# Expert blocks of two sizes, dealt by count, in a two-block fp32 kernel

### Which function is being tuned?

```python
def swiglu(xb, wg, wu, wd):
    return (jax.nn.silu(xb @ wg) * (xb @ wu)) @ wd     # wg, wu 1024 x 512, wd 512 x 1024

def hier_moe(h, lp):                                   # h: 512 x 1024
    ...                                                # group, then top 2 of its 8 experts
    counts = jnp.bincount(flat_e, length=MOE_EXPERTS)
    ...
    yb = lax.map(expert_block, (xin, block_e)).reshape(n_rows, d)
    return jax.ops.segment_sum(yb[dest] * sw[:, None].astype(h.dtype), st, num_segments=t)
```

### What does the change do?

Block slots 0 and 1 keep experts 0 and 1. The other 30 experts are dealt by their row counts: those with more than 64 rows go to the odd slots (128 rows, split as before), the rest fill the even slots, and any over on either side go to what is left. The 15 even slots from 2 on hold 64 rows. Their weights are used as loaded, in native fp32, without high and low parts. The 64 rows stand twice in the gathered tile, once for each half of the columns, and each product is two matmuls that write the upper and the lower 64 partitions of a bank. Weights come in pieces of 1 MB into six slots; from slot 2 on their address comes from a register that holds the expert of the slot. Four pieces are loaded ahead of the router's end; the rest wait for the table of slots. The tiles `XGh`, `XGl`, `GT`, `GTh` and `GTl` exist once instead of twice.

```diff
+    def load(self, sp, end=None):
+        while self.loaded < (len(self.order) if end is None else end):
+            n = self.loaded
+            before = n - len(self.slots)
+            if before in self.first:
+                sp.wait_ge(*self.w_lo.when(self.first[before] + 1))
+            elif before >= 0:
+                sp.wait_ge(*self.pe_out.when(("tile", before)))
...
+        def pe_slots():
+            bank = psum.take(pe, "slots")
+            pe.wait_ge(*dve_out.when("tsl"))
+            mm(bank[:, 0:32], K("tok", 1, 32).to_broadcast([32, 128]), tsl[0:32, :], start=True, stop=True)
+            for p in range(2):
+                ins = mm(bank[64 * p:64 * p + 64, 64:64 + 2 * NBLK], K("ident", 64, 64),
+                         fl[0:64, :, :].rearrange("p a n -> p (a n)"), start=True, stop=True)
...
+            def small_gate_up(j):
+                pe.wait_ge(*S.act_out.when(("xg", j, 0)))
+                bank = psum.take(pe, ("gu", j))
+                for a in range(2):
+                    n0, gate = tiles.whole(pe, j, "eg", a, 4)
+                    n1, up = tiles.whole(pe, j, "eu", a, 4)
+                    for kk in range(4):
+                        k = 4 * a + kk
+                        x = XGs[:, k % 4, 64 * (k // 4):64 * (k // 4) + 64]
+                        for u, w in enumerate((gate, up)):
+                            for f in range(2):
+                                ins = mm(bank[64 * f:64 * f + 64, 256 * u:256 * u + 256], x, w[:, kk, 256 * f:256 * f + 256],
+                                         start=(k == u == 0), stop=(k == 7 and u == 1))
...
+            def small_down(j):
...
+                        for n in range(2):
+                            ins = mm(bank[64 * n:64 * n + 64, :], g, w[:, kk, cols(4 * n, 4)], start=(k == 0), stop=(k == 3))
...
+                found[j] = nc.sync.value_load(eids[0:1, j:j + 1], min_val=0, max_val=31)
+                w = I[name][bass.ds(found[j], 1)].rearrange("e p k n -> p (e k) n")
+            return w[:, 2 * a:2 * a + 2, :] if name == "ed" else w[:, 4 * a:4 * a + 4, :]
...
+        tiles = ExpertTiles(nc, [j > 1 and j % 2 == 0 for j in range(32)], weights, raw_pairs + [p[:, :] for p in pairs],
+                            HLB, x_load, x_hi, x_lo, pe_out)
...
+        tiles.load(sp, 4)
...
-        ring.load(sp, ring.start_of("f11", 0))
-        pe_experts(ring, psum, S, blocks)
+        sp.wait_ge(*dve_out.when("ixs"))
+        tiles.load(sp)
+        pe_experts(tiles, psum, S, blocks)
```

More of the change, by code:

```diff
@@ L19 @@
 OVB = 3
+SMALL = 64
+NPAIR = 4
 NBLK = 32 + NOV
@@ L51 @@
 KM["slot"] = _n
+_n += 1
+KM["half"] = _n
 _n += 1
@@ L153, in __init__ @@
         self.raw_free, self.half_free = [(i, None) for i in range(NRAW)], [(i, None) for i in range(NHL)]
-        self.split, self.at, self.limit = 0, 0, len(self.keys)
+        self.split, self.at = 0, 0
+        kinds = [what for what, _k, _r in events]
+        held = kinds.index("hold") if "hold" in kinds else len(kinds)
+        until_hold = kinds[:held].count("take")
+        self.limit = until_hold
         self.slots_now = NRAW
@@ L169, in __init__ @@
                 self.done[key] = self.split
+            elif what == "hold":
+                self.limit = len(self.keys)
+                self.advance()
             elif what == "lend":
@@ L178, in __init__ @@
                 self.slots_now = NRAW
-                self.limit = len(self.keys)
+                self.limit = until_hold
                 self.advance()
@@ L199, in advance, with __init__, add, upto @@
             self.split += 1
+class ExpertTiles:
+    def __init__(self, nc, small, source, slots, halves, loads, hi_made, lo_made, pe_out):
+        self.nc, self.small, self.source, self.slots, self.halves = nc, small, source, slots, halves
+        self.loads, self.w_hi, self.w_lo, self.pe_out = loads, hi_made, lo_made, pe_out
+        self.order, self.tile_of, self.first, self.part_of, self.ends, self.group = [], {}, {}, [], [], {}
+        self.loaded = self.hi_made = self.lo_made = 0
+        n = len(small)
+        for j in range(n + 1):
+            if j < n:
+                self.add(j, "gu", [("eg", 0), ("eu", 0), ("eg", 1), ("eu", 1)] if small[j]
+                         else [("eg", 0), ("eg", 1), ("eu", 0), ("eu", 1)])
+            if j:
+                self.add(j - 1, "down", [("ed", 0), ("ed", 1)])
+    def add(self, j, kind, tiles):
+        for name, a in tiles:
+            n = len(self.order)
+            self.tile_of[(j, name, a)] = n
+            if not self.small[j]:
+                self.first[n] = len(self.part_of)
+                self.part_of += [(n, 0), (n, 1)]
+            self.order.append((j, name, a))
+        self.group[(kind, j)] = len(self.ends)
+        self.ends.append(len(self.part_of))
+    def upto(self, kind, j):
+        g = self.group[(kind, j)]
+        return min(self.ends[g] + AHEAD, self.ends[min(g + 1, len(self.ends) - 1)])
+    def raw(self, n):
+        return self.slots[n % len(self.slots)]
+    def load(self, sp, end=None):
[6 more added lines that the diff above has]
+                sp.wait_ge(*self.pe_out.when(("tile", before)))
+            source = self.source(*self.order[n])
+            k = source.shape[1]
+            self.nc.sync.dma_start(self.raw(n).rearrange("p (k n) -> p k n", k=k), source).then_inc(
+                *self.loads[n % len(self.slots)].next(n))
+            self.loaded += 1
+    def part(self, h):
+        n, p = self.part_of[h]
+        i = h % NHL
+        return self.halves[:, i, 0, :], self.halves[:, i, 1, :], self.raw(n)[:, 1024 * p:1024 * p + 1024], n
+    def hi(self, act, end):
+        while self.hi_made < end:
+            h = self.hi_made
+            hi, _lo, raw, n = self.part(h)
+            act.wait_ge(*self.loads[n % len(self.slots)].when(n))
+            if h >= NHL:
+                act.wait_ge(*self.pe_out.when(("part", h - NHL)))
+            self.nc.scalar.activation(hi, raw, ACT.Copy).then_inc(*self.w_hi.next(h))
+            self.hi_made += 1
+    def lo(self, dve, end):
+        while self.lo_made < end:
+            h = self.lo_made
+            hi, lo, raw, _n = self.part(h)
+            dve.wait_ge(*self.w_hi.when(h))
+            self.nc.vector.tensor_tensor(lo, raw, hi.bitcast(F32), ALU.subtract).then_inc(*self.w_lo.next(h))
+            self.lo_made += 1
+    def split(self, pe, j, name, a, k):
+        h = self.first[self.tile_of[(j, name, a // 2)]] + a % 2
+        pe.wait_ge(*self.w_lo.when(h))
+        hi, lo, _raw, _n = self.part(h)
+        return h, hi.rearrange("p (k n) -> p k n", k=k), lo.rearrange("p (k n) -> p k n", k=k)
+    def whole(self, pe, j, name, a, k):
+        n = self.tile_of[(j, name, a)]
+        pe.wait_ge(*self.loads[n % len(self.slots)].when(n))
+        return n, self.raw(n).rearrange("p (k n) -> p k n", k=k)
@@ L247, in take_back, with hold @@
         self.events.append(("back", None, None))
+    def hold(self):
+        self.events.append(("hold", None, None))
     def number(self):
@@ L340, in build @@
         w_early = [signal(f"w_early{i}", 16) for i in range(NMORE)]
-        w_more = [signal(f"w_more{i}", 16) for i in range(NMORE)]
+        x_load = [signal(f"x_load{i}", 16) for i in range(2 + NPAIR)]
+        x_hi, x_lo = signal("x_hi"), signal("x_lo")
         params_in, consts_in, x_again, ctx_in = (signal(n, 16) for n in ("params_in", "consts_in", "x_again", "ctx_in"))
@@ L389, in build @@
         YD = nc.dram_tensor("y_scratch", (1024, 1024), F32, kind="Internal").ap()
+        H2_HALVES, YD_HALVES = (t.rearrange("r (h n) -> (r h) n", h=2) for t in (H2, YD))
         raw = place("raw", [128, NRAW, 1024])
@@ L491, in build @@
         XG = [here(f"XG{i}", [128, 1024]) for i in range(2)]
[L492 to L501, removed]
+        XGh, XGl = (here("XG" + p, [128, 8, 128], FR) for p in "hl")
+        YO = [here(f"YO{i}", [128, 1024]) for i in range(2)]
+        pairs = [here("pair2", [128, 2048])]
+        EARLY_YI = cur[0]
+        GT = here("GT", [128, 512])
+        GTh, GTl = (here("GT" + p, [128, 4, 128], FR) for p in "hl")
+        pairs.append(here("pair3", [128, 2048]))
+        assert cur[0] <= AT + 8192
+        phase(AT + 8192)
+        pairs = [here(f"pair{i}", [128, 2048]) for i in range(2)] + pairs
+        XGs = place("XGs", [128, 4, 128], off=W1 + 2048)[:, :, :]
+        GTs = place("GTs", [128, 2, 128], off=EARLY_YI + 512)[:, :, :]
         phase(W1)
@@ L580, in build @@
         GWB = rc(128)[0:36, :]
+        bgv, slv, pbi, hi15, bgs, dia, tsl, esl = (rc(32) for _i in range(8))
+        hn, scol, SL = rc(1), rc(1), rc(4, 2)
+        ixf = rc(2, NBLK)
         aa = TMP[5][:, 0:384].rearrange("p (t h) -> p t h", t=6)
@@ L618, in build @@
         ring = Weights(nc, I, lambda k: resolve(I, k),
-                       [raw[:, i, :] for i in range(NRAW)] + [early[:, i, :] for i in range(NMORE)]
```

(236 more changed lines are left out.)

68 lines of the change are left out of this document (38 added, 30 removed).

### What did one profiled run look like?

How to read it: one execution, slowest core, us unless ns; L and a number is a source line. 1 busy time by engine, 2 the same in 40 slices (tenths; PEclk the granted TensorE clock), 3 DMA queues, 4 the chain that set the end, 5 groups by cost and what they waited for, 6 DMA issues and landing times.

```text
span 2590.4 us, 31130 instructions
## 1 busy us (share of the span) xinstructions
PE 2515.3 (97%) x12254; PEld 2006.0 (77%) x12254; DVE 1652.4 (64%) x2246; ACT 1253.1 (48%) x1780; POOL 297.4 (11%) x256
## 2 busy tenths in 40 slices
PE   6999999999999999999999989999999999999999
PEld 4867768687777778888888877888888777888887
DVE  3676766778446689999999975434444577543442
ACT  2424343344445468888888854222243456422221
POOL 0010211112223211111111111000023000100000
PEclk9999999999999989999999999999999999999999
DMA  7324252432545279999999942232232111323322
GB/s 266 113 71 171 86 176 85 142 102 98 175 147 199 77 274 364 367 357 367 366 371 361 352 163 98 73 115 98 75 129 80 49 41 52 112 83 97 106 78 78
DMA packets 145321, 428.17 MB, mean 165 GB/s; under 512 B 21328, under 2 KB 35920, under 8 KB 144016
## 3 DMA queue, kind: packets, MB, share of 16 engines
q1 hardware_dynamic: 119136, 377.43, 41.6%
q0 software_dynamic: 13072, 23.49, 2.7%
q10 hardware_dynamic: 12960, 25.17, 2.6%
HBM read 415.53 MB, written 35.65 MB: 174 GB/s over the span
## 4 chain that ended last, share of the span: by engine, by line
PE 83%; DVE 7%; ACT 4%; DMA 3%; issue 2%; POOL 1%; SPq 0%; ACTq 0%; DVEq 0%; POOLq 0%
PE bank L631 17%; PE bank L633 17%; PE bank L632 17%; PE bank L1185 5%; PE bank L1187 5%; PE bank L1186 5%; PE bank L1165 2%; PE bank L1167 2%; PE bank L1166 2%; DVE HLB L318 2%; ACT HLB L307 1%; PE bank L1154 1%; DMA raw<-in_wxbc 1%; PE bank L1490 1%; PE bank L1513 1%
## 5 line engine op out<-in xcount | busy, mean ns | idle before, releaser
L318 DVE TENSOR_TENSOR HLB<-raw,HLB 128x1024 fp32r<-128x1024 f32 (+1 forms) x460 | 555.0, 1219 | 400.6 <-ACT HLB L307 399.1
L307 ACT ACTIVATE HLB<-raw 128x1024 fp32r<-128x1024 f32 (+1 forms) x468 | 470.5, 1018 | 335.9 <-PE bank L633 270.6
L631 PE MATMUL bank<-HTh,HLB 128*128 128x512 f32 (+1 forms) x1358 | 546.8, 403 | 14.4 <-DVE HLB L318 11.2
L633 PE MATMUL bank<-HTh,HLB 128*128 128x512 f32 (+1 forms) x1358 | 529.7, 390 | 0.0
L632 PE MATMUL bank<-HTl,HLB 128*128 128x512 f32 (+1 forms) x1358 | 526.6, 388 | 0.0
L631 PEld LDWEIGHTS bank<-HTh,HLB 128*128 128x128 f32 x1358 | 257.8, 190 | 95.2 <-issue 27.8
L633 PEld LDWEIGHTS bank<-HTh,HLB 128*128 128x128 f32 x1358 | 257.5, 190 | 57.5
L632 PEld LDWEIGHTS bank<-HTl,HLB 128*128 128x128 f32 x1358 | 258.2, 190 | 52.8 <-issue 1.9
L318 DVE TENSOR_TENSOR HLB<-more,HLB 128x1024 fp32r<-128x1024 f32 x210 | 249.5, 1220 | 14.6 <-ACT HLB L307 12.3
L307 ACT ACTIVATE HLB<-more 128x1024 fp32r<-128x1024 f32 x210 | 218.3, 1063 | 32.7 <-PE bank L1187 23.0
L1185 PE MATMUL bank<-HLB,XGh 128*128 128x512 f32 x512 | 206.3, 403 | 0.5 <-DVE XGl L2785 0.5
(11 more groups left out here) (566 smaller groups left out, 4142.7 us busy)
## 6 DMA issues: line engine op xcount, KB each, us to landing
raw<-in_f SPq DMA_DIRECT2D x120, 512.0 KB, 3.4
more<-in_eg SPq DMA_DIRECT2D x74, 512.0 KB, 5.9
more<-in_eu SPq DMA_DIRECT2D x71, 512.0 KB, 6.5
more<-in_ed SPq DMA_DIRECT2D x65, 512.0 KB, 5.6
raw<-in_ed SPq DMA_DIRECT2D x63, 512.0 KB, 5.8
raw<-in_eu SPq DMA_DIRECT2D x57, 512.0 KB, 6.3
raw<-in_eg SPq DMA_DIRECT2D x54, 512.0 KB, 5.9
raw<-in_wada SPq DMA_DIRECT2D x40, 512.0 KB, 4.1
```

The lines of the kernel that those rows point to most:

```text
L307: self.nc.scalar.activation(hi, raw, ACT.Copy).then_inc(*self.w_hi.next(n))
L318: self.nc.vector.tensor_tensor(lo, raw, hi.bitcast(F32), ALU.subtract).then_inc(*self.w_lo.next(n))
L631: mm(bank, ah, bh, start=(start and i == 0), stop=False)
L633: ins = mm(bank, al, bh, start=False, stop=(stop and i == n - 1))
```

### How fast was the old version?

| | before |
|---|---|
| median (3 runs) | 2586.64 us (2584.52 to 2587.11) |
| profiled execution, own time | 2591.79 us |
| profiled execution, span | 2590.4 us |
| TensorE busy | 2515.3 us (97%) |
| VectorE busy | 1652.4 us (64%) |
| ScalarE busy | 1253.1 us (48%) |
| mean DMA rate over the span | 165 GB/s |

### Did it help?

Change in run time: -2.2%.

The changed kernel takes 2529.22 us (median of 4 runs, 2527.24 to 2532.3) against 2586.5 us before: ratio 0.9776, 95% interval 0.9764 to 0.9787, or 57 us less. The profiled execution spans 2528.0 us, 62.4 less than before (that execution of before, at 2591.79 us, lay 5 us over its median). Nearly all of the saving is in the expert stage: its first gate product starts at 921.35 us (before 923.4), its last down product at 1448.2 us (before 1511.4), and TensorE takes up the rows that the experts leave at 1453.7 us (before 1516.9), 63.2 us earlier.

The account below looks back on a forecast made before the run. The prediction took TensorE and the weight loads to run out together in the expert stage, with the change relieving TensorE alone. 10 + 8 - 3 = 15 us saved gave 2570 us, between 2545 and 2595.

Parts of the forecast that it names:

- the term of 10 us: Expert stage: with loads the only limit, DMA time goes from 98.3% to at most 100%, worth about 10 us over 570 us.
- the sum of 15 us: Whole kernel: 10 us from DMA time plus 8 us of idle DMA, less 3 us before the loads, saves 15 us.
- Larger pieces: Weight loads: pieces twice as large may raise the rate a little; nothing in the sum, some of the range.
- freed of about 100 us: Expert stage: 15 pairs of blocks, column tiles side by side, free about 100 us of TensorE.
- priced at 11.5 us: Expert stage, TensorE: a 64-row block takes 11.5 us if the two column tiles run side by side.
- The rival in which the tiles run one after the other: Expert stage: 64-row blocks cost 22.9 us and some transposes against 18.2, adding 80 us: 2665 us; slower in all 0.21.
- The loads did become the limit: Expert stage: a pair costs TensorE about 30 us against the loads' 36 us, so loads become the only limit.
- The start was to cost 3 us: Before loads by register address: some eight dependent VectorE steps and a turn through TensorE cost about 3 us.
- the 8 us at the end of the stage: Last blocks: DMA idle for a fifth of 1480 to 1520 us, 8 us, waiting for TensorE; most comes back.

### Why was the prediction wrong?

The direction was right; the size was not: 57 us against 15 forecast, and 2529.22 us lies outside the range of 2545 to 2595.

**The main cause.** In the kernel before, TensorE alone set the pace of the expert stage: from 1100 to 1300 us it was busy all 200 us. The weight loads could go 8 to 9% faster with the same rows of 4 KB (393 to 396 GB/s against 364), and were held back because slots came free at TensorE's pace. The 64-row blocks freed TensorE, and the stage then ran at what the loads can do. The proof is in two runs. With a third of the matmuls, and a third of VectorE's work on the weights, left out of the kernel before and nothing done to its loads, the rate went from 364 to 393 GB/s and the time from 2585.89 to 2538.28 us. With all 32 blocks at 128 rows inside the new arrangement, larger pieces and all, the rate stayed at 364 GB/s and the time was 2597.59 us, 68 us above the changed kernel.

**The step that failed** was the term of 10 us: that DMA time can only go from 98.3% to 100%. It took the busy share of the DMA engines as the part of their capacity in use. It is not. With half of the experts' weight bytes left out, the engines moved 225 GB/s and still counted as busy for 0.69; at 364 GB/s they counted as 0.99 with rows of 4 KB and 0.96 with rows of 8 KB; full, they moved 393 to 396 GB/s with 4 KB and 403 with 8 KB. The ceiling that this reading gives, 69.16 MB in 0.929 of 200 us or 372 GB/s, was an artefact of that. With its weights in rows of 4 KB, as before, the changed kernel took 2542.94 us, 43.9 less than the 2586.8 us of before: that is what the sum of 15 us (10, and 8 at the end of the stage, less 3 at its start) measured, and longer rows, below, brought the rest. By measured rates the sum is easy: a stage of about 570 us at 364 GB/s takes 570 x 364 / 403 = 515 us at 403, some 55 us less, as an estimate. The trace of before held the hint: from 960 to 1480 us TensorE never waited, and ScalarE waited for TensorE and not for weights. The loader's own wait for a free slot is no such hint. It was 400.6 of 520 us before, but with a third of the matmuls left out and the loads full it was still 322 of 440 us. Here a queue held back by its consumer had room, whatever its share said.

The Trainium skill, Perfetto Trace Analysis, Identifying the Most-Contended Engine, advises against occupancy as the measure for DMA, because with 16 engines it misleads. The runs agree, with 0.69 busy at 225 GB/s. The same page, Roofline, gives about 435 GB/s as what one core's 16 engines can move; the fullest window of 40 us here shows 419 GB/s and the mean over 200 us 403.

**Larger pieces** were given nothing in the sum. They bring 13.7 us: with each piece brought in as two transfers of 4 KB rows the changed kernel took 2542.94 instead of 2529.22 us, and with one transfer of two 4 KB runs 2546.44 us. So length of run counts, not number of transfers, and it counted only where the loads bind: with all blocks at 128 rows the rate was 364 GB/s with the larger pieces too.

**What held.** TensorE was to be freed of about 100 us: with half the weight bytes left out, where TensorE is busy all the time, the kernel took 2493.73 us, 93 below before. A 64-row block was priced at 11.5 us with the column tiles side by side; its products take 7.06 + 3.61 = 10.7 us. The rival in which the tiles run one after the other, at 2665 us, is out. The loads did become the limit: that same run is 35.5 us faster than the changed kernel. The start was to cost 3 us: from the last statistics matmul of the router (880.11 us, before 884.92) to the first gate product (921.35, before 923.4) it is 41.2 us against 38.5, so 2.7 us more. Whether the 8 us at the end of the stage came back was not measured by itself: the last weights now land at 1437.1 us, 11.1 us before the last down product starts, and TensorE pauses before that block's down products for 2.7 us, where it had paused for 2.1.

### What carries over to other kernels?

When a transfer queue and an engine both look full, ask who waits: where the consumer never pauses and no engine waits for a landing, as here before, the queue may have more to give than its busy share admits. A loader that waits for free slots does not settle it: it did so here with the loads held back and with the loads full. Test the ceiling before building on it, by leaving out compute with all the loads kept, and by leaving out bytes with all the compute kept; two runs like that bracket what either side is worth. A run of contiguous bytes twice as long helped here only where the loads bind.

### What did the runs show of the hardware?

The recorded time of a DMA packet went up as demand went down. A packet of 3.6 KB took 149 ns with the engines full (the changed kernel with its pieces halved, 396 GB/s), 157 ns in the kernel before (364 GB/s; 92.9% of 16 engines' 200 us over 18989 packets) and 178 ns with half of the experts' weight bytes left out (225 GB/s). Packets of 7.3 KB took 289 ns in the changed kernel, 40 ps a byte, against 41 for 3.6 KB, both with the engines full.

Two native fp32 products on the two halves of the columns, each with its own moving data, took the time of one: 8 down products of 512 columns in 3.61 us, or 0.90 us a pair, against 0.95 us for one alone.
